# Other slots for the dilated transposes and the compression MLP in the background of a two-block transformer kernel

**Profiler page.** How to read it: one execution, slowest core, us unless ns; L and a number is a source line. 1 busy time by engine, 2 the same in 40 slices (tenths; PEclk the granted TensorE clock), 3 DMA queues, 4 the chain that set the end, 5 groups by cost and what they waited for, 6 DMA issues and landing times.

```text
span 1517.8 us, 18953 instructions
## 1 busy us (share of the span) xinstructions
PE 1508.3 (99%) x7596; PEld 1249.0 (82%) x7596; DVE 891.4 (59%) x1420; ACT 626.9 (41%) x980; POOL 134.0 (9%) x147
## 2 busy tenths in 40 slices
PE   9999999999999999999999999999999999999998
PEld 7888888888888888888888888888888887777886
DVE  6556765557545633344865576565648465667645
ACT  6343333337433323233734333333556442544345
POOL 2101000001012500001100101000000020001100
PEclk9999999999999999999999999999999999999999
DMA  5556365432322322333245646443232472211322
GB/s 182 125 141 170 110 162 124 112 107 88 94 87 84 97 83 84 97 97 111 84 111 139 144 124 152 121 113 111 83 97 81 110 151 57 57 43 55 125 84 96
DMA packets 132856, 162.99 MB, mean 107 GB/s; under 512 B 19385, under 2 KB 87169, under 8 KB 132769
## 3 DMA queue, kind: packets, MB, share of 16 engines
q1 hardware_dynamic: 122080, 138.56, 30.8%
q0 software_dynamic: 10688, 23.22, 8.5%
HBM read 159.11 MB, written 2.65 MB: 107 GB/s over the span
## 4 chain that ended last, share of the span: by engine, by line
PE 97%; ACT 1%; DVE 1%; DMA 0%; issue 0%; POOL 0%; POOLq 0%; ACTq 0%
PE G L58 78%; PE X L58 16%; PE X L61 2%; PE G L61 1%; ACT sq_t L64 0%; DMA raw<-in_w_in_dram 0%; ACT whi L64 0%; ACT xh L64 0%; DVE prb L76 0%; ACT prb L64 0%; ACT f L64 0%; DVE xl L73 0%; DVE h L73 0%; ACT post L64 0%; DVE f L70 0%
## 5 line engine op out<-in xcount | busy, mean ns | idle before, releaser
L70 DVE TENSOR_TENSOR wlo<-raw,whi 128x1024 fp32r<-128x1024 f32 (+3 forms) x245 | 294.9, 1207 | 344.5 <-ACT whi L64 344.3
L58 PE MATMUL G<-xh,whi 128*128 128x512 f32 (+1 forms) x1168 | 454.8, 391 | 0.2 <-ACT whi L64 0.2
L58 PE MATMUL G<-xl,whi 128*128 128x512 f32 (+1 forms) x1168 | 449.9, 387 | 0.4 <-DVE xl L73 0.4
L58 PE MATMUL G<-xh,wlo 128*128 128x512 f32 (+1 forms) x1168 | 449.5, 386 | 0.3 <-issue 0.3
L64 ACT ACTIVATE whi<-raw 128x1024 fp32r<-128x1024 f32 (+3 forms) x245 | 251.7, 1031 | 402.1 <-DMA raw<-in_ffn_w_up_dram 185.6
L58 PEld LDWEIGHTS G<-xl,whi 128*128 128x128 f32 x1168 | 219.3, 188 | 46.0 <-DVE xl L73 0.8
L58 PEld LDWEIGHTS G<-xh,whi 128*128 128x128 f32 x1168 | 219.2, 188 | 44.5 <-issue 0.8
L58 PEld LDWEIGHTS G<-xh,wlo 128*128 128x128 f32 x1168 | 219.5, 188 | 42.9 <-DVE wlo L70 0.4
L58 PE MATMUL G<-whi,xh 128*128 128x512 f32 (+2 forms) x256 | 96.9, 379 | 0.0
L58 PE MATMUL G<-whi,xl 128*128 128x512 f32 (+2 forms) x256 | 95.1, 372 | 0.2 <-DVE xl L73 0.2
L58 PE MATMUL G<-wlo,xh 128*128 128x512 f32 (+2 forms) x256 | 94.7, 370 | 0.0
(11 more groups left out here) (304 smaller groups left out, 2093.8 us busy)
## 6 DMA issues: line engine op xcount, KB each, us to landing
raw<-in_w_in_dram SPq DMA_DIRECT2D x55, 512.0 KB, 3.7
raw<-in_ffn_w_gate_dram SPq DMA_DIRECT2D x88, 256.0 KB, 2.9
raw<-in_ffn_w_up_dram SPq DMA_DIRECT2D x88, 256.0 KB, 3.1
raw<-in_ffn_w_down_dram SPq DMA_DIRECT2D x28, 512.0 KB, 3.7
chain<-in_ffn_w_down_dram POOLq DMA_DIRECT2D x24, 512.0 KB, 5.9
raw<-in_w_in_dram SPq DMA_DIRECT2D x12, 384.0 KB, 3.2
chain<-in_ffn_w_down_dram SPq DMA_DIRECT2D x8, 512.0 KB, 4.9
pair_sum<-in_ffn_w_down_dram SPq DMA_DIRECT2D x8, 512.0 KB, 4.8
```

The costliest lines, as they stand in the source:

```text
L58: return self.e.matmul(out, lhs, rhs, start=start, stop=stop, skip_group_check=onto) if self.e else Idle()
L70: return self.e.tensor_tensor(*a) if self.e else Idle()
```

**Old kernel.**

- median of 3 runs: 1519.88 us (1519.85 to 1520.49)
- the profiled execution's own time: 1519.88 us
- its span in the trace: 1517.8 us
- PE (TensorE matmul) busy: 1508.3 us, 99%
- PEld (weight load) busy: 1249.0 us, 82%
- DVE (VectorE) busy: 891.4 us, 59%
- ACT (ScalarE) busy: 626.9 us, 41%
- POOL (GpSimd) busy: 134.0 us, 9%
- granted TensorE clock: 0.999 of full
- PE in the chain that ended last: 97%

**Computes.**

```python
def compress(a, pe_, w1_, w2_):           # keys and values; 31 blocks of 32 tokens, stride 16
    blk = a[:, cmp_idx] + pe_[None, None, :, None, :].astype(a.dtype)
    flat = jnp.moveaxis(blk, 3, 2).reshape(B, n_cmp, G, CMP_BLOCK * E)
    return jax.nn.silu(flat @ w1_) @ w2_

k_cmp = compress(kc_raw, pe[0], w1[0], w2[0])
v_cmp = compress(vc_raw, pe[1], w1[1], w2[1])
s_c = jnp.einsum("bqgrd,bngd->bqgrn", qb, k_cmp) * scale
...
def _dilated_mixer(q, k, v):
    ...
        o, lse = _dilated_group(q[:, :, sl], k[:, :, sl], v[:, :, sl], window, dil)
    ...
    alpha = jax.nn.softmax(jnp.stack(lses, axis=0), axis=0)
    y = jnp.concatenate([alpha[gi][..., None].astype(outs[gi].dtype) * outs[gi]
                         for gi in range(len(DIL_PAIRS))], axis=2)
```

**Modification.** In the dilated part the first transposes move from slot 12 to slot 9 on TensorE, VectorE and ScalarE, with `combine` from slot 10 to slot 8, and the four turns then come five slots apart and not four. The turn of the position embedding (`turn_pe`) and all after it come a slot later, until the scores of the compressed keys, which keep slots 33 and 34. The hidden layer of the compression is done for the keys first (22 steps of 32 in slot 30, ten in slot 31) and then for the values (twelve in slot 31, 20 in slot 32), where before both went together in slots 29 and 30; VectorE and ScalarE take the keys' activation in slot 32 and the values' in slot 33.

```diff
@@ -979,14 +979,14 @@
                     for n in DIL_TURNS[u]:
                         scores(n)
                     yield
-                for _ in range(8):
+                for _ in range(5):
                     yield
                 for u in range(4):
                     if u:
                         for n in DIL_TURNS[u - 1]:
                             weigh(n)
                     turn_p(u)
-                    for _ in range(3):
+                    for _ in range(4):
                         yield
                     if u == 3:
                         turn_pe()
@@ -1009,17 +1009,17 @@
 
                 pe.wait_ge(w1_in, "w1")
                 pe.wait_ge(w2_in, "w2")
-                def hidden(l0, l1):
-                    pe.wait_ge(mixed, ("blk", 1))
-                    pe.wait_ge(od_done, 0)
+                def hidden(kv, l0, l1):
+                    pe.wait_ge(mixed, ("blk", kv))
+                    if kv:
+                        pe.wait_ge(od_done, 0)
                     for l in range(l0, l1):
-                        for kv in range(2):
-                            for g in range(2):
-                                sl = slice(64 * g, 64 * g + 64)
-                                to = 64 * (g ^ kv)
-                                t = pe.matmul(X[3 * kv][to:to + 64, 0:31], w1s[sl, kv, l, :], (blk1 if kv else blk)[sl, :, l], l == 0, l == 31)
-                            if l == 31:
-                                t.then_inc(*cmp_done.event(("h", kv)))
+                        for g in range(2):
+                            sl = slice(64 * g, 64 * g + 64)
+                            to = 64 * (g ^ kv)
+                            t = pe.matmul(X[3 * kv][to:to + 64, 0:31], w1s[sl, kv, l, :], (blk1 if kv else blk)[sl, :, l], l == 0, l == 31)
+                    if l1 == 32:
+                        t.then_inc(*cmp_done.event(("h", kv)))
 
                 def coarse_scores(i0, i1):
 
@@ -1033,11 +1033,12 @@
                                 if (i, r_) == (3, 2):
                                     t.then_inc(*cmp_done.event(("s", g)))
 
-                hidden(0, 16)
-                yield
-                hidden(16, 32)
-                yield
-                yield
+                hidden(0, 0, 22)
+                yield
+                hidden(0, 22, 32)
+                hidden(1, 0, 12)
+                yield
+                hidden(1, 12, 32)
                 pe.wait_ge(mixed, ("hcs", 0))
                 for g in range(2):
                     sl = slice(64 * g, 64 * g + 64)
@@ -1658,14 +1659,13 @@
                     for n in DIL_TURNS[u]:
                         score(n)
                     yield
-                for _ in range(6):
+                for _ in range(4):
                     yield
                 combine()
                 yield
-                yield
                 for u in range(4):
                     turn_p(u)
-                    for _ in range(4):
+                    for _ in range(5):
                         yield
                     weigh(u)
 
@@ -2464,11 +2461,10 @@
 
                 yield
                 hidden(0)
-                hidden(1)
-                yield
                 yield
                 dve.wait_ge(cmp_done, ("o", 0))
                 dve.tensor_copy(kcs[:, 0:31], X[2][:, 64:95]).then_inc(*mixed.event("kcs"))
+                hidden(1)
                 yield
                 dve.wait_ge(cmp_done, ("v", 1))
                 dve.wait_ge(const, "zeros")
```

**After the run.** The kernel now needs 0.55% more time.

The changed kernel took 1528.50 us (median of 6 runs, 1526.32 to 1529.88) against 1519.87 us (6 runs, 1519.54 to 1520.49): a ratio of 1.0055, interval 1.0044 to 1.0066, or some 8.5 us more. The profiled execution took 1527.52 us with a span of 1525.4 us, 7.6 us over the span of before.

What follows compares the result with a forecast made beforehand. The prediction took TensorE, busy for 99% of the span, to bound the kernel. It summed 1519.9 + 4.1 + 0.8 - 0.3 = 1524.5 us, with a range of 1521.5 to 1527.0 us.

Steps and rivals of the forecast that it cites:

- The wait for the statistics: First transposes in the dilated part: moved three slots ahead, TensorE waits for the scaled probabilities, leaving 4.1 us of work behind.
- The hidden layer: Compression: key and value matmuls no longer alternate, two array quadrants in turn and not four; 0 to 2.5 us, 0.8 likely.
- The wait behind the hidden layer: Compression, behind the hidden layer's second half: TensorE's wait of 0.27 us may go, counted as 0.3 us less.

**Why the forecast of slower was right and its size wrong.**

**The main cause.** The change makes TensorE, which is busy for 99% of the span, wait for the softmax statistics and then run at half clock, and it makes the hidden layer of the compression use two quadrants of the array in place of four. With the early transposes alone the kernel took 5.9 us more than before (1526.13 against 1520.22 us); with the changed hidden layer alone, and the transposes in their old slots, 2.9 us more (1523.07 us). Together that is 8.8 us, and the change cost 8.6 us (1528.50 against 1519.87 us). The larger part is the early transposes, and of that the larger part is the three slots of work that the wait pushes behind it.

**The wait for the statistics: right.** The prediction said that VectorE cannot scale the probabilities sooner, since the DMA that brings the statistics back lands when it did, so that transposes three slots earlier only wait and leave three slots of work, 4.1 us, behind them. In the changed kernel the combining began at 1229.46 us of the span (1229.47 before), and TensorE waited 3.12 us on VectorE's scaled probabilities.

**What follows the wait: missing from the sum.** The prediction let TensorE resume as if the wait left nothing behind. The trace shows the granted clock at 0.50, the 1.2 GHz level, from 1231.5 us, the end of the wait, until 1234.9 us. The eight transposes ended at 1234.12 where they had ended at 1233.60 us, of which less than 0.1 us is the whole trace's shift, and the next 30 matmuls took 7.25 us, against 6.83 us in a run whose clock stayed full. So the term of 4.1 us measured 4.1 + 0.5 + 0.4 = 5.0 us in the profile. A run can lose more: with the early transposes alone, the profiled one waited 3.87 us, had the half clock for 6.8 us, and took 8.64 us over those 30 matmuls. The times spread as well. The kernel before stays within 1 us over its 6 runs beside the changed one (2.2 us over 25 runs beside the experiments); the changed one runs from 1526.32 to 1529.88 us, and its four runs with a mean clock of 0.997 are the four slowest of eleven (1528.92 us and over). With the transposes only one slot early, a wait of 0.72 us ahead of them and some 0.8 us between them left the clock at 1.00.

**The hidden layer: right in direction, mis-sized.** The prediction put 0 to 2.5 us, 0.8 likely, on two quadrants in use in place of four. It measured 3.1 us: 256 passes took 7.4 us (29 ns each) in the changed kernel and 4.3 us (17 ns) before. The row it read in the kernel before was the right one, four passes on two quadrants in 0.30 us together, but it was only looked at and not divided. The median pass of the four lasts 228 ns, by the view of the weight tile in the kernel before (ns of one, then first and last start):

```profile
L58 PE MATMUL X<-hcs,w2s x4: 218/228/239, 1273.5 to 1273.6; 64*64 64x31 f32 x4
```

Three steps from start to start fill 0.30 - 0.23 = 0.07 us, or 24 ns each, and up to 27 ns with the shortest duration. 256 passes at 24 to 27 ns would have been 6.1 to 6.9 us, 1.8 to 2.6 us over the 4.3 us. That is two to three times the 0.8 us that went into the sum, though still under what a long run of such passes showed.

**Quadrants and not banks.** The changed kernel also sends pass after pass to one PSUM bank. When only the quadrants were halved, with keys and values and their banks still by turns, the passes took 30 ns each and the kernel 1523.28 us, 3.1 us over before. The quadrants alone carry the cost.

**The wait behind the hidden layer: right, and slightly small.** The kernel before has an `issue` wait of 0.27 us behind the second half of the hidden layer. The prediction let it go, and it went. The stretch from the transposes on is 5.0 us late, the hidden layer adds 3.1 us, and at the compressed scores the changed kernel is 7.6 us late; so 5.0 + 3.1 - 7.6 = about 0.5 us came back. The kernel with two quadrants and the old order shows the same size: there the wait is gone too, and the twelve matmuls around it took 2.94 us in place of 3.40 us.

**The sum.** Forecast: 4.1 + 0.8 - 0.3 = 4.6 us. Profile: 5.0 + 3.1 - 0.5 = 7.6 us. Of the 3.0 us that the sum lacks against the profile, 2.3 us are the hidden layer's passes and 0.9 us the half clock, with 0.2 us more given back. Runs: 8.6 us. The further 1.0 us is probably a half clock that lasts longer than in the profiled execution, going by the mean clocks above; no trace of such a run of the changed kernel shows it. The range ended at 1527.0 us, and the median lies 1.5 us above it. Either miss alone would have stayed inside: the hidden layer at its measured size, with the 0.5 us given back, makes the sum about 1526.6 us, and the early transposes at the 5.9 us that they cost alone make it about 1526.3 us. What stays open is why the clock came back sooner in one run than in another; the runs show only that it did.

**What to carry to other kernels.**

Before moving work ahead in an engine that is never idle, find what releases that work and when; a slot ahead of its input is a wait at full price, and on TensorE a wait of some 3 us came with the half clock behind it, while one of 0.7 us, with some 0.8 us more between the transposes, did not. When small matmuls are regrouped, count the array quadrants that stay in use one after another, and divide the shortest run of such passes in the trace into a time per pass before sizing the term. Ask also what a move can win: the idle time that the trace shows there, here 0.27 us, about 0.5 us with what came along.

**What the runs showed of the hardware.**

Passes of 64 rows by 64 columns with 31 moving columns take 17 ns each on average when four quadrants take turns, and 30 ns with two (128 passes in 2.16 us and in 3.86 us). The Trainium skill, page "TensorE: Matmul & The Clock Gate", section "Wait — 56ns, not 53.3ns?", puts a floor of about 25 ns from start to start under small matmuls; with two quadrants the mean of 30 ns lies above that, and with four the measured mean of 17 ns is lower and decides. The granted clock fell to half before the wait for the probabilities had ended, and lasted at half 3.4 us in one run and 6.8 us in another, and the 30 matmuls behind it took 1.4 us longer in the second (8.64 against 7.25 us).
